# Decoder step on one core: recurrence levels placed inside the value products, and the four output norms done as one

**Profiler page.** How to read it: one execution, slowest core, us unless ns; L and a number is a source line. 1 busy time by engine, 2 the same in 40 slices (tenths; PEclk the granted TensorE clock), 3 DMA queues, 4 the chain that set the end, 5 groups by cost and what they waited for, 6 DMA issues and landing times.

```text
span 1267.4 us, 20852 instructions
## 1 busy us (share of the span) xinstructions
PE 1183.8 (93%) x9058; PEld 1054.7 (83%) x9058; DVE 567.1 (45%) x818; ACT 453.2 (36%) x749; POOL 349.9 (28%) x222
## 2 busy tenths in 40 slices
PE   6998999887879999799989999899999999999997
PEld 4997564454559899798979987789999999999997
DVE  4123234666535227577571233475454445422222
ACT  5224355454443223332243243223433343321111
POOL 0232110210112345025203310243443344334441
PEclk9998999787979999799999999999999999999999
DMA  5342330320241434202475253322232332322221
GB/s 175 102 136 57 127 117 1 133 67 1 101 168 37 145 98 157 67 10 83 137 250 197 99 200 137 130 68 78 89 100 68 99 99 69 100 77 78 88 92 71
DMA packets 91394, 130.15 MB, mean 103 GB/s; under 512 B 6676, under 2 KB 78728, under 8 KB 89000
## 3 DMA queue, kind: packets, MB, share of 16 engines
q1 hardware_dynamic: 83448, 101.71, 24.7%
q0 software_dynamic: 7856, 27.11, 6.3%
HBM read 120.38 MB, written 12.59 MB: 105 GB/s over the span
## 4 chain that ended last, share of the span: by engine, by line
PE 83%; DVE 7%; ACT 4%; DMA 3%; issue 2%; SPq 0%; POOL 0%; DVEq 0%; ACTq 0%
PE ring L694 46%; PE ring L668 6%; PE hold L778 6%; PE ring L1123 3%; ACT arena L1636 2%; PE ring L876 2%; PE ring L678 2%; PE ring L1245 1%; PE ring L887 1%; PE hold L906 1%; PE ring L1327 1%; PE ring L754 1%; PE ring L1308 1%; PE ring L1272 1%; PE ring L718 1%
## 5 line engine op out<-in xcount | busy, mean ns | idle before, releaser
L596 POOL TENSOR_TENSOR weight_lo<-w_ring,weight_hi 128x1024 fp32r<-128x1024 f32 (+1 forms) x108 | 263.0, 2436 | 568.0 <-ACT weight_hi L1483 568.0
L1483 ACT ACTIVATE weight_hi<-w_ring 128x1024 fp32r<-128x1024 f32 (+1 forms) x135 | 140.4, 1040 | 417.9 <-PE ring L694 347.7
L694 PE MATMUL ring<-operand_hi,weight_hi 128*128 128x272 f32 (+1 forms) x1264 | 263.6, 290 | 3.1 <-DVE operand_lo L2615 1.7
L694 PE MATMUL ring<-operand_lo,weight_hi 128*128 128x272 f32 (+1 forms) x1264 | 262.5, 289 | 0.0
L694 PE MATMUL ring<-operand_hi,weight_lo 128*128 128x272 f32 (+1 forms) x1264 | 261.4, 288 | 0.0
L694 PEld LDWEIGHTS ring<-operand_hi,weight_hi 128*128 128x128 f32 (+1 forms) x1264 | 198.2, 188 | 7.6 <-issue 7.0
L694 PEld LDWEIGHTS ring<-operand_hi,weight_lo 128*128 128x128 f32 (+1 forms) x1264 | 198.1, 188 | 0.4
L694 PEld LDWEIGHTS ring<-operand_lo,weight_hi 128*128 128x128 f32 (+1 forms) x1264 | 198.0, 188 | 0.4
L1463 ACT ACTIVATE arena<-ring 128x1024 f32<-128x1024 f32 (+8 forms) x100 | 71.2, 719 | 108.8 <-PE ring L694 52.0
L778 PE MATMUL hold<-arena,w_ring 128*128 128x504 f32 (+1 forms) x192 | 76.9, 526 | 0.0
L2520 DVE TENSOR_TENSOR x_res<-x_res,ring 128x544 f32<-128x544 f32 x24 | 17.3, 720 | 129.4 <-PE ring L694 129.3
(11 more groups left out here) (392 smaller groups left out, 1949.9 us busy)
## 6 DMA issues: line engine op xcount, KB each, us to landing
w_ring<-in_w_in SPq DMA_DIRECT2D x13, 1024.0 KB, 7.0
w_ring<-in_ffn_w_gate SPq DMA_DIRECT2D x11, 1024.0 KB, 5.3
w_ring<-in_ffn_w_up SPq DMA_DIRECT2D x11, 1024.0 KB, 5.3
w_ring<-in_ffn_w_down SPq DMA_DIRECT2D x8, 1024.0 KB, 5.3
arena<-in_cache_mem_k SPq DMA_DIRECT2D x6, 1024.0 KB, 7.4
arena<-in_cache_mem_v SPq DMA_DIRECT2D x5, 1024.0 KB, 9.0
w_ring<-in_ca_wk SPq DMA_DIRECT2D x4, 1024.0 KB, 5.3
w_ring<-in_ca_wv SPq DMA_DIRECT2D x4, 1024.0 KB, 5.2
```

What stands on the lines that cost most here:

```text
L596: self.ops.tensor_tensor(half_of(WL, self.x, kk, cols), w, half_of(WH, self.x, kk, cols).bitcast(F32), ALU.subtract).then_inc(sem("weights ...
L694: last = mm(ps[0:cols, hf * 512:hf * 512 + HALF], half_of((WH, WL)[pw], x, KT, cols)[:, i, :], (xh, xl)[px][:, k, hf * HALF:(hf + 1) * HAL ...
L1483: fn(half_of(WH, y, kk, cols), w, COPY).then_inc(sem("weights_hi"), 1)
```

**Starting point.**

| | before |
|---|---|
| median of 3 runs | 1267.21 us |
| the profiled execution | 1269.18 us, span 1267.4 us |
| PE busy | 1183.8 us (93%) |
| DVE busy | 567.1 us (45%) |
| ACT busy | 453.2 us (36%) |
| POOL busy | 349.9 us (28%) |
| mean granted TensorE clock | 0.957 |
| share of PE in the chain that ended last | 83% |

**Reference program.**

```python
log_f = jnp.log(lb + (1.0 - lb) * jax.nn.sigmoid(z))
k = (1.0 - lb) * jax.nn.sigmoid(-z)
v = hi.reshape(B, T, HG_HEADS, HG_DV)
o, S = hgrn2_scan(q, log_f, k, v, S0)      # exact recurrence per token
o = rmsnorm(o, out_g.reshape(HG_HEADS, HG_DV))
o = o * jax.nn.silu(hg)
...
x += W_out [ RMSNorm(NSA group) ++ HGRN2 group ]
x += cross_attn(rmsnorm(x), mem_prompt @ wk, mem_prompt @ wv)
x += swiglu(rmsnorm(x))
```

**Modification.** Three levels go inside each value product, between its steps of three matmuls; level 7 stands behind the first gate product, the key transposes behind the second and third, the state sums behind the third and fourth. The last 32 rows of the value product (the sample tokens) go to a corner of HOLD. The four sums of squares are written to four groups of 32 partitions of HOLD, normalised by one chain, and each is spread to 128 partitions by a product with a row of ones. The first four of the eight k-rows of the first two output tiles stand ahead of this chain's result, and the rest is woven with the spreading, the transposes of the memory and one sample state. ScalarE's and VectorE's orders follow; the load of mem_prompt still waits for `gates_ready`.

```diff
 # the plan
-        item("A", n + 1)
+        for L in range(3 * n + 1, 3 * n + 4):
+            item("A", L)
...
 # TensorE
-            for n, c in enumerate(("hi0", "hi1")):
-                token_major(c, [(c, "p"), (c, "s")])
-                level_scores(n + 1)
+            for n, steps in enumerate(((20, 10, 10), (13, 13, 14))):
+                product = values_product(n)
+                for j, count in enumerate(steps):
+                    for _ in range(count):
+                        next(product, None)
+                    if j == 2:
+                        next(product, None)
+                    level_scores(3 * n + j + 1)
...
+            for m in range(HH):
+                split_product(("hg", m // 2, m % 2), open_item(("hg", m)), range(KT), OPH, OPL, nothing,
+                              True, True).then_inc(psum_full, 1)
+                if m == 0:
+                    level_scores(7)
+                elif m < 3:
+                    keys_to_rows(2 * m - 2)
+                    keys_to_rows(2 * m - 1)
+                if m > 1:
+                    state_sums(m - 2)
...
 # hg_sum
-                    last = mm(ps[:, hf * 512:hf * 512 + HALF], ones[:, :], hK[:, h, hf * HALF:(hf + 1) * HALF],
-                              start=True, stop=True)
+                    last = mm(HOLD[32 * h:32 * h + 32, hf * 512:hf * 512 + HALF], ones[:, 0:32],
+                              hK[:, h, hf * HALF:(hf + 1) * HALF], start=True, stop=True)
...
+            def rows_of_norm(h):
+                open_hold(("rows", h))
+                pe.wait_ge(sem("hg_rstd"), 1)
+                for hf in range(2):
+                    last = mm(HOLD[:, hf * 512:hf * 512 + HALF], ones[32 * h:32 * h + 1, :],
+                              RSTD[32 * h:32 * h + 1, hf * HALF:(hf + 1) * HALF], start=True, stop=True)
+                last.then_inc(hold_full, 1)
...
-            hg_output(0)
-            for h in range(HH):
-                if h + 1 < HH:
-                    hg_output(h + 1)
-                hg_sum(h)
-            sample_state(0)
-            for rows in (range(6), (6,), (7,)):
-                ...
-            for n in range(2):
-                # the transposes of the memory
+            hg_output(0); hg_output(1); hg_sum(0); hg_output(2); hg_sum(1); hg_output(3); hg_sum(2)
+            out_rows(0, 0)
+            hg_sum(3)
+            for k in range(1, 4):
+                out_rows(0, k)
+            for k in range(4):
+                out_rows(1, k)
+            rows_of_norm(0); mem_t(0); rows_of_norm(1); rows_of_norm(2)
+            for m in range(2):
+                out_rows(m, 4)
+            rows_of_norm(3)
+            for k in (5, 6):
+                for m in range(2):
+                    out_rows(m, k)
+            sample_state(0)
+            for m in range(2):
+                out_rows(m, 7)
+            mem_t(1)
...
 # VectorE
-            out_mean(0) ... out_scaled(3)      # four times: mean, refine, scale, lo part
+            ts(two(MEAN[:, :]), halves(HOLD), 1.0 / HK, EPS, ALU.mult, ALU.add).then_inc(hold_free, 1)
+            ...
+            refine(RSTD[:, :], MEAN[:, :], hsc)
+            dve.sem_inc(sem("hg_rstd"), 1)
+            ...
+            out_scaled(0)
+            for h in range(1, HH):
+                out_scaled(h)
+                mixed_lo(3 + h)
+            mixed_lo(3 + HH)
```

More of the change, by code:

```diff
@@ L229, in plan @@
         item(c, "p")
-        item(c, "s")
         half(c, 0)
-        half(c, 1, key=(c, "s"))
-        item("A", n + 1)
+        half(c, 1)
+        for L in range(3 * n + 1, 3 * n + 4):
+            item("A", L)
     for m in range(HH):
@@ L238, in plan @@
         half("hg", m // 2, m % 2, key=("hg", m))
-        item("A", m + 3)
-    item("A", 7)
-    for h in range(HH):
[L242 to L245, removed]
-    for h in range(HH):
-        if h + 1 < HH:
-            item("o", h + 1)
-        item("osum", h)
-    by_feature("wout", 0)
+        if m == 0:
+            item("A", 7)
+        elif m < 3:
+            item("klT", 2 * m - 2)
+            item("klT", 2 * m - 1)
+        if m > 1:
+            item("dS", m - 2)
+    for h in range(HH):
+        item("o", h)
+    chunk("wout", 0)
+    for m in range(2):
+        item("wout", m)
+        half("wout", 0, m)
     for n in range(2):
@@ L309, in plan @@
         hold += [("Ss", rd), ("PV", rd)]
-    hold += [("As",)] + [("dSs", h) for h in range(HH)] + [("cS",), ("cO",)]
+    hold += [("As",), ("osum",)] + [("rows", h) for h in range(HH)]
+    hold += [("dSs", h) for h in range(HH)] + [("cS",), ("cO",)]
     raws = [("c", kv, n) for kv, g4 in CGROUPS for n in group_tiles(kv, g4)]
@@ L423, in build @@
         WKV = [x.rearrange("p r t -> p (r t)")[:, 512 * b:512 * (b + 1)] for x in (qT, qrT) for b in range(4)]
-        kltok = A[:, 0:HH * 640].rearrange("p (h c n) -> p h c n", h=HH, c=5)
         hi = take("hg", 5 * 512).rearrange("p (t n) -> p t n", t=5)
[L427 to L430, removed]
+        T = [None] * 8
+        for L, n in ((2, TOK // 4), (7, SEQ // 128)):
+            T[L] = take("hg", HH * n).rearrange("p (h n) -> p h n", h=HH)
         hsc = take("hg", TOK)
+        kl_at = top["hg"]
+        kltok = A[:, kl_at:kl_at + HH * 640].rearrange("p (h c n) -> p h c n", h=HH, c=5)
+        for L, n in ((1, TOK // 2), (3, SEQ // 8), (4, SEQ // 16), (5, SEQ // 32), (6, SEQ // 64)):
+            T[L] = take("hg", HH * n).rearrange("p (h n) -> p h n", h=HH)
+        take("hg", 2 * TOK)
+        assert top["hg"] >= kl_at + HH * 640
         hK, hQ, hF, hG = [take("hg", HH * TOK).rearrange("p (h t) -> p h t", h=HH) for _ in range(4)]
@@ L559, in past, with values_smp, values_smp_full @@
             return ap.rearrange("p (k w) -> p k w", w=w)[:, :, w // 2:w] if L else ap
+        def values_smp(n):
+            return HOLD[0:NSMP, 512 + n * 256:768 + n * 256]
+        def values_smp_full(e, n):
+            e.wait_ge(sem("half_used"), split_free[splits[(f"hi{n}", 1)]][1])
         BY_ROWS, KH = ("cmp", "sel", "win", "q0", "q1", "hi0", "hi1", "wk", "wv"), KT // 2
@@ L1124, in level_scores @@
                     last.then_inc(psum_full, 1)
-            level_scores(0)
-            for n, c in enumerate(("hi0", "hi1")):
-                token_major(c, [(c, "p"), (c, "s")])
-                level_scores(n + 1)
[L1130 to L1136, removed]
@@ L1137, in _, with values_product @@
-            for h in range(HH):
+            def values_product(n):
+                name = f"hi{n}"
+                ps = open_item((name, "p"))
+                for m in range(2):
+                    x = splits[(name, m)]
+                    pe.wait_ge(sem("weights_lo"), x + 1)
+                    w = [half_of(T_, x, KH, 256) for T_ in (WH, WL)]
+                    for tt in range(QT):
+                        for k in range(KH):
+                            for i, (pw, px) in enumerate(passes):
+                                last = mm(ps[:, tt * 256:(tt + 1) * 256],
+                                          (OPH, OPL)[px][:, m * KH + k, tt * P:(tt + 1) * P], w[pw][:, k, :],
+                                          start=(m == 0 and k == 0 and i == 0 and tt % 2 == 0),
+                                          stop=(m == 1 and k == KH - 1 and i == 2), skip_group_check=True)
+                            if m == 0 and tt == 0 and k == 0:
+                                last.then_inc(psum_full, 1)
+                            if m == 1 and tt == QT - 1 and k == KH - 1:
+                                last.then_inc(sem("values_full"), 1)
+                            yield
+                    if n == 1 and m == 0:
+                        pe.wait_ge(sem("values_in"), 1)
+                    for k in range(KH):
+                        for i, (pw, px) in enumerate(passes):
+                            last = mm(values_smp(n), (OPH, OPL)[px][:, m * KH + k, SEQ:TOK], w[pw][:, k, :],
+                                      start=(m == 0 and k == 0 and i == 0),
+                                      stop=(m == 1 and k == KH - 1 and i == 2), skip_group_check=True)
+                        if k == KH - 1:
+                            last.then_inc(sem("half_used"), 1)
+                        yield
@@ L1138, in _, with keys_to_rows @@
+            level_scores(0)
+            for n, steps in enumerate(((20, 10, 10), (13, 13, 14))):
[6 more added lines that the diff above has]
+                    level_scores(3 * n + j + 1)
+            def keys_to_rows(h):
+                pe.wait_ge(sem("levels"), 15)
                 ps = open_item(("klT", h))
@@ L1142, in _, with state_sums @@
                 last.then_inc(psum_full, 1)
[L1143 to L1146, removed]
+            def state_sums(p):
+                if p == 0:
+                    evac(pe, ("hi0", "p"))
+                    evac(pe, ("hi1", "p"))
                 ps = open_item(("dS", p))
@@ L1175, in hg_sum @@
             def hg_sum(h):
```

(160 more changed lines are left out.)

**Effect.** The kernel now needs 0.56% less time.

The changed kernel takes 1259.70 us (median of 20 runs, 1252.01 to 1265.03) against 1266.56 us before (20 runs, 1259.00 to 1270.97). The ratio is 0.9944 with a 95% interval of 0.9927 to 0.9961: by the ratio 7.1 us faster, where 11 us were forecast. Executions of the changed kernel differ by up to 13 us, so single spans say little; what follows reads stretches between fixed points inside a trace, and takes whole times from medians only.

What follows compares the result with a forecast made beforehand. TensorE was taken to bound the kernel on both sides of the changed stretch: about 16 us of waits and low clock won, less 5 us of new losses, gives 11 us, so 1256 us, with 1250 to 1263 us 8 times in 10.

Steps and rivals of the forecast that it cites:

- What is lost before: TensorE's losses in the stretch before the change: 9.1 us of waits plus low clock, together about 16 us.
- the waits of 4.0 and 2.5 us for VectorE's scaling: TensorE waits 4.0 us in front of levels and 2.5 us in front of the key transposes before the change.
- 5.8 us for the clock at 0.50: Low clock after the longest wait, from 520 us: half of 7.5 us busy and of some 4 us next.
- VectorE just keeps up: Inside value products: a level costs VectorE 5.1 us; a third of a product and the level behind last about 6.5 us.
- The way to a slower kernel, 1273 us: Inside value products VectorE lags, six levels wait 2 us each, clock falls to 0.50; slower by over 0.2%: chance 0.06.
- Waits in the gate products: In the gate products the ring of three tiles is tighter: 2 to 3 us of waits for ScalarE's reads.
- nearly the same products: In the changed stretch TensorE does nearly the same products after the change; only their order differs.
- the wait of 2.6 us for the last lo part: In front of the output product TensorE waits 2.6 us before the change, counted among the 9.1 us of waits.
- 1.2 us of low clock behind it: At 570 to 580 us the granted clock is 0.83, some 3.4 us low, which adds 1.2 us of loss.
- the scalings through one tile: Under the norm chain, four scalings in turn through one HOLD tile leave 2 to 3 us of waits.

Runs made afterwards that it cites:

- the selecting form: The whole change, but each spreading product reads all 128 partitions, weighted by one identity column repeated 128 times; 1252.19 us, ratio 0.9902 to the kernel before.

**Why the prediction was nearly right in sum and wrong in its second half.**

The main cause of the measured 7.1 us is that TensorE no longer stands still and no longer runs slowly around the levels: the stretch from level 0 to the first head's output fell from 101.5 to 89.3 us, by 12.2 us. Windows of that stretch, before and after (stretch, TensorE's busy time, granted clock, DMA share, GB/s):

```profile
437.00:538.00 101.00, 94.04 (x764) 0.92 0.34 105
...
430.00:519.00 89.00, 88.14 (x762) 1.00 0.33 100
```

For practically the same matmuls TensorE stood still 6.1 us less (7.0 us before, 0.9 us after) and was busy 5.9 us less, as its mean clock was 1.00 in place of 0.92. With the moved levels alone the kernel is 10.5 us faster (ratio 0.9917). The new output norms take part of that back: alone they make the kernel 4.4 us slower (ratio 1.0035, interval 1.0010 to 1.0059).

**What is lost before.** The forecast added the waits of 4.0 and 2.5 us for VectorE's scaling, and 5.8 us for the clock at 0.50 behind the longest of them: 12.3 us for this half, from which it took 2 to 3 us for new waits. The traces show 12.2 us won in all. This step held: 6.1 us of standing still and 5.9 us of slow running. By the Trainium skill, "TensorE: Matmul & The Clock Gate", Part 1, What's actually happening, the clock gate follows how busy the engine has been and falls behind idle time; the trace agrees here: before the change the clock fell to 0.50 about 2 us into the wait of 3.5 us and stayed there for some 17 us; after the change it was 1.00 all through the stretch.

**VectorE just keeps up.** Held. The forecast set 5.1 us of VectorE's work per level against a period of some 6.5 us; TensorE waits for a scaling only in front of level 7, 0.3 us. The way to a slower kernel, 1273 us, hung on this point: six waits of 2 us did not come.

**Waits in the gate products.** The forecast gave 2 to 3 us for tiles that ScalarE has not yet read; the trace shows 0.5 and 0.3 us. This term was oversized by some 2 us, so the first half was forecast at about 9.8 us net and gave 12.2 us.

**The front.** Not forecast. Among TensorE's waits before the change was also this one, in front of level 0 (line <- releaser: total, times, longest):

```profile
PE hold L1112 <- ACT arena L1463: 3.1, 1, 3.1
```

ScalarE now splits a part of the values' weights later and so reads the last query tile earlier, and this wait falls from 3.1 to 0.9 us. The stretch ahead of level 0 is 33.9 and 33.6 us in the two kernels with the old order and 31.6 to 31.8 us in the six with the new one.

**The norm half: the step that failed.** The prediction said that TensorE does nearly the same products, that the wait of 2.6 us for the last lo part and 1.2 us of low clock behind it would be won, and that the scalings through one tile would leave 2 to 3 us of waits. It left out the price of the four products that spread a head's scale to 128 partitions. They are new work on the engine that bounds the kernel: 4.4 us at full clock, 6.5 us as they ran. The waits it looked for were only 0.8 and 0.6 us. And it gave the low clock no price in this half, as if it stayed at full speed once the waits were gone. Instead 10.2 us from about 551 us ran at 0.50, in both traces of the change, where TensorE was busy for over 9 of 10 us. For this half it had reckoned 3.8 us won and some 2.5 us lost; the stretch got 6.9 us longer. As an estimate, 3.4 us of the 6.9 are the clock: the stretch had 13.6 us at 0.50 after the change and 6.8 us before, and half of the difference is 3.4. The other 3.5 us are the new products and waits less the wait that went. (The 1.2 us were also too little: TensorE was busy through all of the 3.4 us of low clock behind that wait, which makes 1.7 us.)

**What made the clock fall there.** The spreading products feed the array from one partition. With the same products fed from 128 partitions, 127 of them weighted by zero, no window of the stretch behind the heads' outputs was under 1.00, and the kernel took 1252.19 us against 1258.95 us for the change on the same chip. With 128 rows of ones, which leaves out the right scale of the norm but nothing else, it took 1252.81 us (ratio 0.9883). All four traces with one-row spreading show a fall there (10.2, 10.2, 6.8 and 3.4 us long), neither of the two with the same order of products and 128 rows does. The waits for VectorE are the same in both kinds, so a wait alone is not the cause here. That makes this fall worth 5 to 7 us of the change's time: 5.0 us between two traces on one chip that differ in this fall alone, 6.8 us between the medians. Two parts stay open. Whether it takes all 128 rows or fewer, no run tried. And one row is not the only thing that brings the clock down there: with the levels moved and the old norms kept, whose products feed all 128 partitions, 27.3 us of the same stretch ran at 0.50, and in the kernel before 3.4 us did behind its wait of 2.6 us.

In sum: about 9.8 us reckoned and 12.2 us found in the first half, 2.1 us found in front that were not forecast, and against them 6.9 us of loss where 1.3 us of gain was reckoned. That the total came as near as 7 us to the forecast 11 is in part luck: the 2.4 and 2.1 us made good over half of what the norm half was off. The last 1.7 us, behind the changed part, can't be put down to the change: that part took 681.7 to 685.7 us in eight traces with the same work in it.

**What to carry to other kernels.**

When TensorE bounds a kernel, a "free" broadcast by a product is a term of the sum like any other: its price is that of any product with the same columns, since here one row took as much time as 128. A product that feeds one row can also cost the clock: feed all 128 partitions, with zero weights where nothing is wanted, if the data is there. And test the halves of a combined change apart: here the faster half hid the slower one.

**What the runs showed of the hardware.**

**One row takes the time of 128, and the clock fell behind it.** The least time of a spreading matmul is 387 ns with one row and 391 ns with 128 (partitions fed, then the matmuls' least, median and longest time in ns); the change first, the selecting form second:

```profile
L1251 PE MATMUL hold<-rstd,ones x16: 387/572/817, 546.1 to 556.8; 1*128 1x272 f32 x16
```

```profile
L1251 PE MATMUL hold<-rstd,cst x16: 391/392/497, 549.5 to 556.8; 128*128 128x272 f32 x16
```

That the time does not depend on the rows agrees with the Trainium skill, "TensorE: Matmul & The Clock Gate", Part 2, Step-by-step, where it scales with columns alone. Part 1 of the same page ties the clock to how busy the engine is; here the busy time was over 9 of 10 us on both sides, and the clock fell on the side with one row only, so that rule alone doesn't tell the two apart in this case, and the measurement decides.

**The clock fell in a run of short products without any wait.** In all eight traces the clock fell to 0.50 during the heads' outputs, in six of them in the second head's, with TensorE busy throughout. Those outputs hold 64 matmuls of 4 columns (253 ns each at the median, before). The fall lasted 3.4 us in some executions and 10.2 us in others of the same kernel (the change: 3.4 and 10.2 us), which at half of the difference is 3.4 us of the 13 us by which runs of one kernel differ. More of it lies ahead of the changed part: the time to point a, with no work of the change in it, was 394.9 to 403.0 us in the eight traces, at a mean granted clock of 0.90 to 0.93. Which of the products causes the fall was not tried.

**VectorE's same work took two to three times as long beside GpSimd.** The two scalings of level 6 took 2.63 and 3.44 us after the change, against 1.23 and 1.22 us at level 5 (start, length, engine, operation, and in brackets the idle time before it with what ended it):

```profile
475.60 1.23 DVE L2455 TENSOR_TENSOR arena<-arena 128x1024 f32<-128x1024 f32 x1 [1.91 <-PE ring L1137]
476.74 1.22 DVE L2456 TENSOR_TENSOR arena<-arena 128x1024 f32<-128x1024 f32 x1
...
484.05 2.63 DVE L2455 TENSOR_TENSOR arena<-arena 128x1024 f32<-128x1024 f32 x1 [4.64 <-PE ring L1137]
486.61 3.44 DVE L2456 TENSOR_TENSOR arena<-arena 128x1024 f32<-128x1024 f32 x1
```

GpSimd's products of two tensors ran from 481.85 to about 489 us in the same trace. By the Trainium skill, "SBUF — State Buffer", Terms, the two engines arbitrate for one pair of ports and the loser blocks for the whole instruction; the trace agrees: the two slow scalings took 2.63 and 3.44 us and each ended 1.1 us behind one of GpSimd's instructions (485.6 and 489.0 us). The wait in front of level 7 was still only 0.3 us, since a gate product of 6.1 us lay over it. As an estimate, not tried: behind a third of a value product, which takes 3.5 to 6.8 us in this trace, it would not always have been covered.
